# Where the indexer's products stand in TensorE's order, in a two-layer hybrid attention encoder step

**Profiler page.** One profiled execution on the slowest core, in us unless ns is written; L12 is line 12 of the kernel. 1 busy time (PEld: TensorE's weight loads), 2 busy tenths in 40 slices (PEclk: granted clock), 3 DMA queues, 4 the chain that ended last, 5 costly groups with the idle time before them and its releaser, 6 DMA issues. The chain is left out here.

```text
span 3045.4 us, 34968 instructions
## 1 busy us (share of the span) xinstructions
PE 2591.4 (85%) x11330; PEld 1483.4 (49%) x11330; DVE 1610.8 (53%) x3420; ACT 1092.0 (36%) x2781; POOL 460.0 (15%) x955
## 2 busy tenths in 40 slices
PE   6788788898889798999866887888888897989998
PEld 3344455565555544444333444555655665444443
DVE  2467586765666522352125675767656665223521
ACT  3334345544544422111133343445445444221111
POOL 1210222120011012110012101221200110121100
PEclk9899999999999998899978999989999998988999
DMA  5001000100011241112050010001000112411120
GB/s 174 3 8 43 26 6 9 62 12 15 15 46 46 80 147 53 44 60 87 21 167 3 11 40 26 8 8 62 11 15 16 46 45 78 142 59 44 60 87 21
DMA packets 106637, 145.22 MB, mean 48 GB/s; under 512 B 27608, under 2 KB 85848, under 8 KB 104152
## 3 DMA queue, kind: packets, MB, share of 16 engines
q1 hardware_dynamic: 106456, 142.99, 14.3%
HBM read 113.81 MB, written 28.23 MB: 47 GB/s over the span
## 5 line engine op out<-in xcount | busy, mean ns | idle before, releaser
L1062 PE MATMUL pj<-w_buf,xn_t 128*128 128x512 f32 (+5 forms) x2880 | 972.7, 491 | 35.9 <-ACT sq L1253 10.3
L1062 PEld LDWEIGHTS pj<-w_buf,xn_t 128*128 128x128 f32 x2880 | 546.0, 194 | 390.8 <-issue 267.5
L1435 DVE MAX8 top<-acc 128x8 f32<-128x512 f32 (+5 forms) x384 | 343.6, 895 | 13.2
L1438 DVE MATCH_REPLACE8 acc<-top,acc 128x512 f32<-128x512 f32 (+5 forms) x384 | 336.3, 876 | 0.0
L1833 PE MATMUL sc<-xn_t,mi_t 128*128 128x512 f32 x576 | 281.4, 636 | 3.5 <-DVE kt L2159 1.8
L1050 PE MATMUL tb<-ident,probs 128*128 128x128 f32 x1104 | 176.5, 285 | 121.9 <-ACT idxs L1384 40.3
L1833 PE MATMUL sc<-w_buf,xn_t 128*128 128x512 f32 x576 | 258.2, 594 | 0.0
L1396 ACT ACTIVATE probs<-probs,nmx 128x640 f32<-128x640 f32 (+7 forms) x256 | 193.3, 755 | 159.7 <-DVE nmx L1567 145.2
L1050 PEld LDWEIGHTS tb<-ident,probs 128*128 128x128 f32 x1104 | 126.7, 143 | 183.7 <-issue 106.0
L1221 ACT ACTIVATE z<-pj 128x512 f32<-128x512 f32 (+2 forms) x180 | 74.2, 412 | 382.2 <-issue 203.0
L1084 PE MATMUL sc<-kt,qt 64*128 64x512 f32 (+7 forms) x768 | 204.0, 544 | 7.8 <-ACT kt L1221 7.7
(11 more groups left out here) (271 smaller groups left out, 2890.6 us busy)
## 6 DMA issues: line engine op xcount, KB each, us to landing
w_buf<-in_w_in SPq DMA_DIRECT2D x18, 1024.0 KB, 9.0
mix_scratch<-mixt SPq DMA_DIRECT2D x64, 128.0 KB, 1.8
ct<-in_a_past SPq DMA_DIRECT2D x8, 1024.0 KB, 5.5
kt<-mix_scratch SPq DMA_DIRECT2D x16, 512.0 KB, 4.1
xn_t<-in_w_out SPq DMA_DIRECT2D x2, 4096.0 KB, 14.0
w_buf<-in_w_gate SPq DMA_DIRECT2D x4, 2048.0 KB, 10.8
ct<-in_d_past SPq DMA_DIRECT2D x8, 1024.0 KB, 4.8
out_xs<-xi_more SPq DMA_DIRECT2D x12, 512.0 KB, 2.9
```

The costliest lines, as they stand in the source:

```text
L1062: m = nc.tensor.matmul(pj[:, 0:n], xn_t[:, k, t * P:(t + 1) * P], w[:, k, col:col + n], start=k == 0, stop=k == KC - 1)
L1435: link(dve.max(top8[:, :], x))
L1438: link(dve.match_replace(x, top8[:, :], x, TAKEN))
```

**Starting point.**

- median of 3 executions: 3038.35 us (3038.28 to 3040.16)
- the profiled execution: its time, its span: 3047.14 us, 3045.4 us
- busy: PE, DVE, ACT, POOL: 85%, 53%, 36%, 15%
- granted TensorE clock, mean: 0.932 of full speed
- DMA, mean: 48 GB/s
- index products of the first layer: x80, 89.4 to 824.7 us

**Reference program.**

```python
z = split_columns(rms_norm(x, w['g_in']) @ w['w_in'])
y_a = chunk_band_attention(a_q, a_k, a_v, pa_k, pa_v, w['a_rel_bias'])
y_b = latent_attention(qb_nope, qb_rope, q_pos, kb_nope, kr_all, v_b, k_pos)
y_c = indexed_sparse_attention(c_q, iq, iw, q_pos, c_k, c_v, ik, k_pos, k_sel)
y_d = forgetting_attention(d_q, q_pos, f_cum, d_k, d_v, f_cum, k_pos)
...
def indexed_sparse_attention(q, iq, iw, q_pos, k, v, ik, k_pos, k_sel):
    logits = einsum('bqhd,bkd->bqhk', iq, ik) * IDX_DIM ** -0.5     # 8 indexer heads
    score = einsum('bqh,bqhk->bqk', iw * IDX_HEADS ** -0.5, relu(logits))
    score = where(admissible, score, -inf)
    top_val, top_idx = top_k(score, k_sel)                          # 256 keys of a row
    ...                                                            # softmax attention over them
x = x + concat(y_a, y_b, y_c, y_d, gated) @ w['w_out']
x = x + sigmoid(rms_norm(x, w['g_ple']) @ w['w_ple_gate']) * (p @ w['w_ple_proj'])
```

**Modification.**

`place` takes the indexer's parts where they were spread before. A pick goes into the list at once, behind all products of its own tile, if any still wait; every other part goes into a queue, `waiting`. Ahead of each projection, query up-projection (`upq`), values or scores, which need no turn bank, `let_in(2)` moves parts from the queue into the list, in their order, until two users of a turn bank (`isc`, `tix`) have gone in; an `iproj` sets that count back to two. What waits at a step's end waits on for the next step.

```diff
 def schedule():
-    done, o = [], []
+    done, o, waiting = [], [], []
     behind = indexing()
+
+    def place(key):
+        if key[0] == "pick":
+            while any(x[0] == "isc" and x[1] == key[1] for x in waiting):
+                done.append(waiting.pop(0))
+            done.append(key)
+        else:
+            waiting.append(key)
+
+    def let_in(banks):
+        while waiting and (banks or waiting[0][0] not in ("isc", "tix")):
+            key = waiting.pop(0)
+            banks = 2 if key[0] == "iproj" else banks - (key[0] in ("isc", "tix"))
+            done.append(key)
...
         for key in o:
+            if key[0] in ("proj", "upq", "pv", "sc"):
+                let_in(2)
             done.append(key)
             passed += pe_time(key)
             upto = int(passed / whole * len(mine) + 1e-6)
-            done.extend(picks_first(mine[taken:upto]))
+            for x in picks_first(mine[taken:upto]):
+                place(x)
             taken = upto
-        done.extend(mine[taken:])
+        for x in mine[taken:]:
+            place(x)
         o.clear()
...
     assert not behind
+    done.extend(waiting)
     return done
```

**Effect.** The edit hardly moved the run time (-0.37%).

The median fell from 3038.94 us to 3026.56 us (6 executions each, 3022.3 to 3035.03 after), a ratio of 0.9963 with a 95% interval of 0.9953 to 0.9973: 12.4 us, or 0.37%, faster. The profiled execution took 3022.3 us with a span of 3020.5 us; it is the fastest of the six, and that of before (3047.14 us) lies above all six of its own. So the 25 us between the two spans are twice the measured gain, and a few us in a stretch may be no part of it.

A forecast was written before the change was run, and what follows sets the result against it. TensorE, busy 85% of the span, was taken as the bound. Savings of 20 and 3 us less costs of 7 and 4 net 12 us a layer, 24 over two, about 20 after clock: 3018 us, range 2990 to 3044.

The forecast's parts named there:

- most of the 27.5 us should go, perhaps 20: Turns behind index products: 27.5 us in 24 waits for ScalarE's relu to free a turn bank; perhaps 20 us saved.
- The queue gives the split more time, perhaps 3 us: Index products waiting for the split of their operands, 8.2 us: the queue gives the split more time, saving perhaps 3 us.
- some 7 us more on products: Second index product at a place often waits for a turn's last evacuation: some 7 us more, up from 10.5 us.
- 4 us on softmaxes: Softmaxes standing behind two additions on VectorE: a new cost of 4 us.
- The forecast gain: Whole kernel: net 12 us a layer, 24 us over the two, about 20 us after the clock's share.
- A denser TensorE may give a few us back in its granted clock: TensorE over both layers: being denser, it may lose a few of the 24 us through its granted clock, leaving about 20.

**Why the prediction held in its size and failed in its mechanism.**

It forecast 3018 us, with 2990 to 3044 us as its range, and faster with a chance of 0.70; it measured 3026.56 us, a gain of 12.4 us where some 20 were forecast. The direction and the order of the gain were right, but the time came from a place that the prediction had no term for. That is luck in good part.

**The main cause.** The change is faster because it moved one thing that it wasn't about. In the list of before, the split of the operands of the first index product, that product and its addition stood ahead of the norms of A's first tile. VectorE stood 47.81 us at that addition, and TensorE waited 5.10 us for the split and then 5.58 us for the normalised q and k. With six entries, those norms with their gate, turn and stores, put ahead and no product moved anywhere else, the kernel took 3019.37 us, a ratio of 0.9933 (0.9915 to 0.9951) to before; with the old first step and the new placement everywhere behind it, it took 3044.99 us, a ratio of 1.0015 (1.0002 to 1.0027). Counted from the same instruction to the same landmark, the first steps of the two layers took 66.0 and 65.9 us before, 57.5 and 58.0 us with the change, and 56.2 and 58.5 us with the six entries alone. The wait of turns for `qk` on VectorE stood in the trace of before, 10.9 us in four waits, the longest 5.6 us. The prediction gave it no term.

**The turns wait because an index product holds one of the two banks until its relu is done, and most of the 27.5 us should go, perhaps 20.** The waits for relus fell from 27.5 to 2.0 us, and TensorE's idle time before the turns of probabilities from 60.8 to 38.1 us, as forecast. (Only 20.0 of the 27.5 us were theirs; the rest stood before other turns.) The step that failed is that TensorE would keep this. Over all users of the turn banks it idled 124.6 us in the first layer before and 123.0 us after, and the figure of before includes the 5.6 us at the start of the layer. What the turns of probabilities no longer lost, others lost by waiting for ScalarE's copies of turned probabilities: the turns of q and k in the other groups (17.5 us of such waits after), the sums of forget values (1.7 to 7.4 us idle), the turns of q and k of group B (2.3 to 6.2 us) and the index products (18.9 to 30.0 us). By stage, the waits of bank users for ScalarE's relus and copies came to 21.5 us before and 20.4 after in A's tiles 1 to 7 with B's first, and in D to 32.5 and 33.9. A turn waits for the bank's use two before it. That these turns now stand closer behind the turns of probabilities, whose copy the product had hidden, is read from the list; no run took that wait away alone. The prediction took the name of the last releaser for the cause.

**The queue gives the split more time, perhaps 3 us.** The other way: products waited 8.2 us for splits before and 11.4 us after in the first layer. A split uses no bank, but it stays in the queue behind the turns before it and can come into the list right ahead of its own first product. In B its wait grew from 3.1 to 5.4 us.

**A new cost, as both banks must be free at one place: some 7 us more on products, and 4 us on softmaxes.** Products waited 11.1 us more (18.9 to 30.0), of which 3.2 us are the split and the rest, 7.9 us, banks: this term was sized well. It was booked for the products alone, and not for the turns, which pay in B as well (in the first layer 10.4 us for copies after, 4.6 before). The 4 us on softmaxes did not show where they were looked for: turns waited 18.1 us before and 18.4 us after for ScalarE's probabilities.

**What the range hid.** The forecast gain was one figure for stages that went opposite ways. With the new placement in group A alone the kernel took 3001.28 us, on the same chip as the change itself at 3023.17 us and before at 3039.1 us. So the change is a placement in A that is worth 37.8 us and one from B on that costs 21.9 us. In the profiled executions 20.9 us of the loss lie in B's tiles 1 to 7, 11.0 us of it in waits and the rest in the granted clock.

**A denser TensorE may give a few us back in its granted clock.** No run shows such a loss, and no row stood behind the term. The mean granted clock was 0.932 of full speed in the profiled execution of before and 0.933 to 0.937 in the six of the change. In the first step it rose from 0.81 to 0.88, and in the stretch behind it from 0.95 to 0.98. The two levels can be seen in 12 us stretches (84 to 120 us). Before:

```profile
84.00:96.00 12.00, 1.32 (x4) 0.71 (x5) 2.95 (x6) 1.95 (x5) 5.35 (x6) 0.50 0.00 0
96.00:108.00 12.00, 10.52 (x27) 5.00 (x25) 1.25 (x6) 3.07 (x9) 0.00 (x0) 0.79 0.00 0
108.00:120.00 12.00, 10.61 (x32) 6.50 (x33) 7.37 (x18) 5.06 (x14) 1.24 (x2) 0.86 0.01 3
```

After:

```profile
84.00:96.00 12.00, 6.43 (x12) 3.16 (x13) 0.42 (x1) 2.11 (x8) 3.41 (x4) 0.63 0.00 0
96.00:108.00 12.00, 9.89 (x30) 5.63 (x29) 6.85 (x16) 5.57 (x13) 0.11 (x1) 0.86 0.00 1
108.00:120.00 12.00, 10.09 (x34) 4.86 (x33) 8.97 (x24) 3.31 (x9) 3.39 (x5) 1.00 0.01 1
```

Before, TensorE worked 1.32 us of 12 and the clock stood at 0.50, the level of 1.2 GHz; from 108 to 120 us it averaged 0.86, against 1.00, the level of 2.4 GHz, after. The Trainium skill, "TensorE: Matmul & The Clock Gate", section "What's actually happening", says that a clock gate passes a part of the pulses by how busy the engine has been recently, half rate being the idle state. By that rule fewer and shorter gaps give a better clock, and the first step's trace agrees (0.81 to 0.88).

**What stays open.** Why the stretch behind the first step (A's tiles 1 to 7 with B's first, 269.0 us in both layers before) got faster isn't settled. With the list of before in that stretch and the new placement ahead of it, it took 264.5 and 265.1 us, with the same waits (41.1 and 40.7 us). With the list of before there and only the six entries moved ahead, it took 268.75 and 265.9 us, so a denser first step alone doesn't explain it. With the old first step and the new placement behind it, it took 263.0 and 265.6 us, of which about 2 us are shorter waits: there the placement itself helps, mostly at a better clock. The clock also differs where nothing changed: C took 157.2 us at 0.96 in one trace and 163.6 us at 0.92 in another. Why a small shift of the work upstream does that wasn't found, so the shares of waits and clock in B (11.0 and some 10 us of 20.9) are those of the profiled executions and not exact.

**What to carry to other kernels.**

When a rule moves many small things, cut both traces at the same landmarks and look at each stretch before looking at any wait. Here the moves behind the first step together cost a little (ratio 1.0015), and six entries at the start of a layer, moved alone, gained more (ratio 0.9933) than the whole change (0.9963). A wait on a shared bank carries the name of its last releaser: before booking it as a gain, ask what the same instruction and the bank's next users wait for once that releaser is gone, and compare the sum over all users (124.6 and 123.0 us here). Where several engines walk one list, look first for an entry that stops an engine for long (VectorE's 47.81 us, of which it would have waited 12 us in any order) ahead of work whose inputs are there, and move that work alone.

**What the runs showed of the hardware that was not expected.**

TensorE's granted clock, the share of full speed that the profile shows as granted, changed the time of a stretch whose instructions, order and waits were the same. B's tiles 1 to 7 in the second layer took 242.18 us at 0.94 with the new placement in the first step alone and 234.35 us at 0.98 with it in all of A, with 30.4 and 30.8 us of waits: 7.8 us in 242 with no wait behind them. In one trace, that of the six entries moved ahead, the first steps of the two layers took 56.2 us at 0.90 and 58.5 us at 0.85, with one list.
